# A hybrid decoder step on one core: ScalarE's order in the state-space loop, an unread matmul ahead of each block's output products, and VectorE's order around two projections

## The chip, the cores and the metric

The kernel runs on one core of one Trainium2 chip. The metric is device time in microseconds (us), the median of the runs shown. The profile is of one execution; its times count from its first instruction. The engines are TensorE (PE; its weight loads are PEld), VectorE (DVE), ScalarE (ACT), GpSimd (POOL) and SyncE (SP). Each runs its own queue in order and waits on semaphores. TensorE has two levels of clock, 2.4 GHz (granted share 1.00) and 1.2 GHz (0.50).

## The reference

Two layers run over 288 columns of activations (256 prompt positions and 8 sequences of 4 new tokens), 1024 channels. Layer 0 mixes latent attention with gated linear attention, layer 1 is a state-space layer; after each come a squared-ReLU unit of 4096 and a gated embedding. What matters here:

```python
# layer 1: 64 groups of 16 channels, one complex state of 64 per group
lr = mag * cos(a_im * dt); li = mag * sin(a_im * dt)      # the coefficients
x = associative_scan(s5_combine, ...)                      # over positions
y = Re(C x) + d * n
g = gelu(y)
zg = g @ w_glu
out = zg[..., :D] * sigmoid(zg[..., D:])
# every layer
a = relu(rmsnorm(h, g) @ w_up); h = h + (a * a) @ w_down
```

## The kernel before

The program is written by hand, engine by engine; the order of each engine's instructions is the order of its code, and every dependence is a counted semaphore. A planner (`plan`) gives each group of products a PSUM bank and says how often the bank must have been read (evacuated) before it is written again. "main" groups use banks 0 to 3 in turn, "side" groups 4 to 7. `bank(name)` makes TensorE wait for that.

Weights come as units of 128 x 2048 numbers through a ring of five buffers (SyncE issues them). For most projections a unit is split into a high and a low part in fp32r: ScalarE copies the high part (`hi_unit`, L1354), VectorE subtracts it from the unit (`lo_unit`, L1728), and TensorE does three matmuls for each block of 128 x 128 weights (L774 to L776). The activations are split in the same way (`n_lo` L1732, `gained_hi` L1330, `gained_lo` L1737). Where no split is named, a product is in four-byte floats, and the profile has two rows for each such matmul.

*Start of layer 0's up projection.* `up_first_units` does the first four outputs (two units) for seven of eight blocks, then the sums of squares (L755, L756), then the eighth blocks. ScalarE makes the inverse norms `rs` from the sums (`rsqrt`, L1335 and L1336). VectorE's `up` evacuates an output with ReLU and `rs` (L2036) and then does a unit's low part if one is due; ScalarE squares it (L1504) and does high parts. In the same stretch VectorE computes the coefficients of the state-space layer (`s5_prepare`, L2091 to L2144), for which ScalarE supplies an exponential and two sines (L1553 to L1555); both functions need a table load.

*The state-space loop.* It goes over eight blocks of four groups. For block i, TensorE turns the normed inputs into states' inputs (`inputs`, L1241, 8 matmuls of 72 columns), moves a later block's activations into place (`shifted`, L1177, 4 matmuls of 288 columns on 32 weight columns each), and makes the output (`outputs`: 4 matmuls of 72 columns, L1249, then 8 of 71 that read the states, L1255 and L1256). VectorE norms the moved inputs (`normed_inputs`, L2213), rotates them (L2225, L2226, L2232, L2233), scans (L2241), and rotates the states back (L2247 to L2254). ScalarE copies the sample positions' inputs (`sample_inputs`, L1623) and start states (`sample_states`, L1628), the scan's last state (`last_states`, L1633) and applies the Gelu to the output (`mixed`, L1640, four instructions). VectorE's L2232 waits for L1623; the scan of block i waits for the last state of block i - 2. TensorE runs three blocks of inputs ahead of the outputs. `keep_busy` (L1221) is a matmul of 288 columns whose result nothing reads; four such matmuls stand ahead of the loop.

*The gated unit.* Eight units (`glu0` to `glu7`), each with a value and a gate output, 24 matmuls of 288 columns for each. The Gelu's result is split in two halves of four blocks (`n_hi_half`, L1647, and `n_lo`). For each unit ScalarE does, in order, the high part of the next projection's input and its Square for the output before (`h_parts`), the high part of a unit two ahead, and the sigmoid (L1532 to L1535); VectorE (`gated`) does that unit's low part, the product with the value, the sum into the residual `hT` (L2062), the low part of the next projection's input and, twice, a sum of squares (L1745). Then comes layer 1's up projection.

Of the kernel before, what the change touches and what calls it, by code (L numbers as in the profile page):

```python
# [24 lines left out]
T = TP + TN  # L25
# [84 lines left out]
def plan():  # L110
# [91 lines left out]
    for L in range(2):  # L202
        if L == 1:
# [12 lines left out]
            for i in range(0, 8, 2):  # L216
                for n in (i, i + 1):
                    main(("glu_a", n))
                    main(("glu_g", n))
# [27 lines left out]
def program(nc, ins, outs):  # L247
    g = plan()
    ctx = ExitStack()
    with ctx:  # L250
# [466 lines left out]
        def _(pe):  # L717
# [527 lines left out]
            def outputs(i):  # L1245

                ps = bank(("y5", i))
                for n, blk in enumerate(each_block(i)):
                    pe.matmul(ps[:, J * n:J * n + J], toep[:, blk].rearrange("p i c -> p (i c)"), ustk[:, blk],  # L1249
                              start=n == 0, stop=False, skip_group_check=True)  # L1250
# [42 lines left out]
        def _(act):  # L1293
# [257 lines left out]
            rsqrt(rs[:, :], ("ss", 1))  # L1551
# [4 lines left out]
            table_with_exp_and_ln()  # L1556
            for i in range(6):
# [91 lines left out]
            for i in range(-2, 8):  # L1649
                if i + 2 < 8:  # L1650
                    sample_inputs(i + 2, 0)
                    sample_inputs(i + 2, 1)
                    sample_states(i + 2)
                    last_states(i + 2)
                if i >= 0:
                    mixed(i)
                if i == 4:
                    n_hi_half(0)
                if i == 5:
                    hi_unit(U["glu0"])  # L1660
                if i == 6:
# [38 lines left out]
        def _(dve):  # L1700
# [348 lines left out]
            def gated(base, values, gates, unit_of=None, after=None, normed=False):  # L2049

                for i in range(8):
# [29 lines left out]
            copied(dve, ("ss", 1))  # L2081

            def s5_prepare():
# [17 lines left out]
                up(0, range(0, 1))  # L2101
# [6 lines left out]
                for (pr, pi), (xr, xi) in (((l2r, l2i), (lr, li)), ((l4r, l4i), (l2r, l2i))):  # L2108
# [5 lines left out]
                    if pr is l2r:  # L2114
                        up(0, range(1, 2))
                up(0, range(2, 3))
# [6 lines left out]
                up(0, range(3, 4))  # L2123
# [25 lines left out]
                up(0, range(4, 5))  # L2149
# [134 lines left out]
            lo_half(1, 0)  # L2284
# [3 lines left out]
            lo_half(1, 1)  # L2288
            parts[0] += 2
# [22 lines left out]
            def h_lo_parts(i):  # L2312
                if i:
                    dve.wait_ge(h_gated, 8 + i)
                    if i < 7:
# [180 lines left out]
```

## Time and profile before

| | us |
|---|---|
| median of 3 runs (lowest, highest) | 1099.26 (1097.96, 1101.6) |
| profiled execution, its own time | 1100.49 |
| its span, first to last instruction | 1098.8 |
| TensorE busy | 1043.7 |
| VectorE busy | 551.4 |
| ScalarE busy | 414.5 |

The mean granted clock of the span is 0.946. Times of single rows are starts from the beginning of the span, then lengths. A row for several instructions (x16) runs from the first one's start to the last one's end, and the end of a matmul lies beyond the start of the next one, so distances between starts tell what one costs. In square brackets stands the idle time of the engine ahead of the row and what ended it.

### The profile page before, as it was taken

What the parts mean: (1) busy time and instruction counts of PE and PEld (TensorE: products, weight loads), DVE (VectorE), ACT (ScalarE), POOL (GpSimd) and SP (SyncE); (2) the same over time, 40 slices, a digit from 0 to 9 for tenths busy, and PEclk for the clock granted to TensorE, in tenths of its full rate; (3) what the DMA queues carried; (4) which work ended last, traced back from release to release, by engine and by line L of the source; (5) the groups of instructions that cost most, each with busy time, mean ns of one, the idle gap of its engine ahead of it and who ended that gap; (6) DMA issues with size and microseconds to landing.
All of it is one profiled execution on the core that took longest, in us unless ns stands there. A gap on an engine that the chain in (4) does not pass through costs nothing.

```text
span 1098.8 us, 16432 instructions
## 1 busy us (share of the span) xinstructions
PE 1043.7 (95%) x6342; PEld 872.5 (79%) x6342; DVE 551.4 (50%) x965; ACT 414.5 (38%) x711; POOL 138.1 (13%) x236
## 2 busy tenths in 40 slices
PE   6998979999999969999999999999999999999997
PEld 5997536556665537889987777778999999999997
DVE  4441675556445234398451002349665675634454
ACT  6423343343123113357341001633456555533343
POOL 3441000000014303000031001850000000000000
PEclk9998978999789979999999999999589999999999
DMA  7447001211225423434432343031034444433341
GB/s 293 163 164 294 28 1 30 76 36 34 77 92 171 152 78 125 154 129 178 154 138 98 148 153 152 2 148 55 1 137 154 154 156 174 171 153 154 154 153 44
DMA packets 33758, 135.26 MB, mean 123 GB/s; under 512 B 5257, under 2 KB 16777, under 8 KB 21010
## 3 DMA queue, kind: packets, MB, share of 16 engines
q1 hardware_dynamic: 26786, 116.71, 29.1%
q0 software_dynamic: 6896, 17.51, 4.8%
q8 instruction: 50, 0.82, 0.3%
q14 instruction: 26, 0.21, 0.1%
HBM read 130.04 MB, written 4.17 MB: 122 GB/s over the span
## 4 chain that ended last, share of the span: by engine, by line
PE 77%; DVE 11%; ACT 5%; issue 4%; POOLq 1%; DMA 1%; POOL 1%; DVEq 0%; ACTq 0%
PE ps L805 17%; PE ps L774 12%; PE ps L775 12%; PE ps L776 11%; PE ps L965 8%; DVE ring_split L1728 2%; PE ps L870 1%; PE ps L968 1%; PE ps L1241 1%; POOLq L609 1%; PE ps L1030 1%; PE ps L1249 1%; PE ps L1256 1%; PE ps L1255 1%; ACT glu_hi_split L1354 1%
## 5 line engine op out<-in xcount | busy, mean ns | idle before, releaser
L965 PE MATMUL ps<-arena 128*128 128x512 f32 x256 | 147.3, 667 | 0.0
L805 PE MATMUL ps<-arena,ring 128*128 128x288 f32 x512 | 124.3, 406 | 0.0
L805 PEld LDWEIGHTS ps<-arena,ring 128*128 128x128 f32 x512 | 97.2, 190 | 26.8
L968 PEld LDWEIGHTS ps<-arena 128*128 128x128 f32 x256 | 51.0, 199 | 66.2 <-issue 66.2
L774 PE MATMUL ps<-nhi_split,hi_split 128*128 128x288 f32 x320 | 95.2, 298 | 1.7 <-DVE up_lo_split L1737 1.6
L776 PE MATMUL ps<-nhi_split,ring_split 128*128 128x288 f32 x320 | 94.1, 294 | 0.0
L1728 DVE TENSOR_TENSOR ring_split<-ring,hi_split 128x2048 fp32r<-128x2048 f32 x36 | 82.2, 2286 | 23.0 <-ACT hi_split L1354 23.0
L1861 DVE TENSOR_REDUCE arena<-arena 128x8 f32<-128x512 f32 x64 | 43.5, 684 | 78.6 <-ACT arena L1429 78.6
L774 PE MATMUL ps<-up_nhi_split,up_hi_split 128*128 128x288 f32 x256 | 76.6, 299 | 4.4 <-DVE ring_split L1728 2.4
L1354 ACT ACTIVATE hi_split<-ring 128x2048 fp32r<-128x2048 f32 x36 | 68.7, 1910 | 31.4 <-PE ps L776 22.7
L2030 DVE TENSOR_TENSOR hT<-hT,ps 128x288 f32<-128x288 f32 x24 | 10.9, 453 | 132.9 <-PE ps L805 100.8
L774 PE MATMUL ps<-a2hi_split,hi_split 128*128 128x288 f32 x256 | 75.8, 296 | 0.0
L775 PE MATMUL ps<-up_lo_split,up_hi_split 128*128 128x288 f32 x256 | 75.5, 295 | 0.0
L775 PE MATMUL ps<-up_lo_split,hi_split 128*128 128x288 f32 x256 | 75.5, 295 | 0.0
L775 PE MATMUL ps<-a2lo_split,hi_split 128*128 128x288 f32 x256 | 75.5, 295 | 0.0
L776 PE MATMUL ps<-up_nhi_split,ring_split 128*128 128x288 f32 x256 | 75.3, 294 | 0.0
L776 PE MATMUL ps<-a2hi_split,ring_split 128*128 128x288 f32 x256 | 75.3, 294 | 0.0
L1429 ACT ACTIVATE arena<-ps 128x512 f32<-128x512 f32 x64 | 38.0, 595 | 97.3 <-PE ps L965 93.7
L805 PE MATMUL ps<-nT,ring 128*128 128x288 f32 x256 | 63.7, 406 | 0.6 <-DVE nT L2025 0.6
L1325 ACT ACTIVATE sq<-hT 128x288 f32<-128x288 f32 x48 | 20.7, 436 | 113.4 <-DVE hT L2030 63.4
L774 PEld LDWEIGHTS ps<-nhi_split,hi_split 128*128 128x128 f32 x320 | 60.0, 187 | 2.2 <-DVE up_lo_split L1737 1.9
L776 PEld LDWEIGHTS ps<-nhi_split,ring_split 128*128 128x128 f32 x320 | 60.3, 188 | 0.0
(377 smaller groups left out, 2343.2 us busy)
## 6 DMA issues: line engine op xcount, KB each, us to landing
ring<-in_stream SPq DMA_DIRECT2D x97, 1024.0 KB, 4.9
arena<-in_ckvT SPq DMA_DIRECT2D x64, 128.0 KB, 2.0
arena<-in_ckv POOLq DMA_DIRECT2D x49, 128.0 KB, 2.6
arena<-in_wu POOLq DMA_DIRECT2D x1, 2176.0 KB, 10.2
arena<-in_s POOLq DMA_DIRECT2D x4, 512.0 KB, 3.8
out_gla_s<-arena POOLq DMA_DIRECT2D x4, 512.0 KB, 2.9
arena<-in_ckv SPq DMA_DIRECT2D x15, 128.0 KB, 2.3
hT<-in_x SPq DMA_DIRECT2D x2, 576.0 KB, 4.5
```

The lines of the kernel that those rows point to most:

```text
L609: return pool.value_load(table[0:1, n:n + 1], min_val=0, max_val=POOL - 1)
L774: pe.matmul(ps[:, 0:T], wh[:, k, col:col + P], xh, start=first and k == which[0], stop=False)
L775: pe.matmul(ps[:, 0:T], wh[:, k, col:col + P], xl, start=False, stop=False)
L776: mm = pe.matmul(ps[:, 0:T], wl[:, k, col:col + P], xh, start=False, stop=last and k == which[-1])
L805: mm = pe.matmul(ps[base:base + m, 0:T], wv[:, k, col:col + m], rhs(k), start=first and k == 0, stop=last and k == blocks - 1)
L965: mm = pe.matmul(ps[:, :], pages[:, p % 4, j, k], wuk[:, k], start=k == 0, stop=k == KB - 1)
L968: mm = pe.matmul(sc[:, 32 * j:32 * j + 32], pages[:, p % 4, j, k], qabs[:, k, b], start=False, stop=j == 1 and k == KB - 1, skip_group_che ...
L1325: act.activation(sq3[:, slot], h3[:, b], ACT.Square).then_inc(sq_ready, 1)
L1354: act.activation(hi_part(v)[:, :], ring[SPLITS[v] % RING][:, :], ACT.Copy).then_inc(hi_ready, 1)
L1429: act.activation(ksq[:, n % 2].rearrange("p h n -> p (h n)"), ps[:, :], ACT.Square).then_inc(bank_of(name), 1)
L1728: V.tensor_tensor(lo_parts[slot][:, :], ring[slot][:, :], as_whole(hi_part(v)[:, :]), ALU.subtract).then_inc(unit_split, 1)
L1861: V.tensor_reduce(ssq[:, (k + j) * NS + b], ksq[:, j], AX.X, ALU.add).then_inc(ksum_ready, 1)
```

## The change

The planner's order of `glu_a` and `glu_g` is written in another way and is the same. On TensorE, each block's `outputs` begins, behind the wait for the bank, with one `keep_busy` matmul into the bank that the products then overwrite; and of the gated unit, unit 0 alone is done in two halves, where units 0 and 1 took turns by halves. On ScalarE, the inverse norms of layer 0's up projection come behind the exponential and the sines; in the loop, `last_states` of a block comes one turn later, behind the next block's inputs. On VectorE, the wait for the inverse norms and the first five evacuations of the up projection come behind the chain of coefficients, where they were ahead of it and in it; unit 1 of the gated unit gets its low part as a whole, behind the split of the Gelu's second half; and in `gated` the low part of the next projection's input and the sum of squares stand ahead of the product, where they stood behind the sum.

```diff
             def outputs(i):
 
                 ps = bank(("y5", i))
+                keep_busy(ps[:, 0:T], 1)
...
-            for i in range(2):
-                pe.wait_ge(glu_first, i + 1)
-                glu_pieces(i, 0, 4, split_wait(2) if i == 0 else None)
-            for i in range(2):
-                split_unit(f"glu{i}")
-                glu_pieces(i, 4, 8, split_wait(2) if i == 0 else None)
-            for i in range(2, 8):
+            pe.wait_ge(glu_first, 1)
+            glu_pieces(0, 0, 4, split_wait(2))
+            split_unit("glu0")
+            glu_pieces(0, 4, 8, split_wait(2))
+            for i in range(1, 8):
                 split_unit(f"glu{i}")
                 glu_pieces(i, 0, 8)
...
-            rsqrt(rs[:, :], ("ss", 1))
             act.wait_ge(s5_angle, 1)
...
             table_with_exp_and_ln()
+            rsqrt(rs[:, :], ("ss", 1))
...
-            for i in range(-2, 8):
-                if i + 2 < 8:
-                    sample_inputs(i + 2, 0)
-                    sample_inputs(i + 2, 1)
-                    sample_states(i + 2)
-                    last_states(i + 2)
-                if i >= 0:
-                    mixed(i)
-                if i == 4:
+            for i in range(10):
+                if i < 8:
+                    sample_inputs(i, 0)
+                    sample_inputs(i, 1)
+                    sample_states(i)
+                if 1 <= i < 9:
+                    last_states(i - 1)
+                if i >= 2:
+                    mixed(i - 2)
+                if i == 6:
                     n_hi_half(0)
...
                     if unit_of:
                         lo_unit(unit_of(i))
+                    if between:
+                        between(i)
                     ps = result(dve, values[i])
...
             add_squares(1, 2)
-            copied(dve, ("ss", 1))
...
-                up(0, range(4, 5))
+                copied(dve, ("ss", 1))
+                up(0, range(0, 5))
...
-            lo_half(1, 0)
             lo_half(0, 1)
             for b in range(4, DB):
                 n_lo(2, b, glu_nhi)
-            lo_half(1, 1)
-            parts[0] += 2
+            parts[0] += 1
+            lo_unit(U["glu1"])
...
-            gated(8, [("glu_a", i) for i in range(8)], [("glu_g", i) for i in range(8)], unit_of=lambda i: U[f"glu{i}"] + 2, after=h_lo_parts)
-            for b in (6, 7):
-                dve.wait_ge(h_gated, 8 + b + 1)
-                gained_lo(3, b, prm("g_mlp1"), to=up1_lo)
+            gated(8, [("glu_a", i) for i in range(8)], [("glu_g", i) for i in range(8)], unit_of=lambda i: U[f"glu{i}"] + 2, between=h_lo_parts)
+            dve.wait_ge(h_gated, 16)
+            gained_lo(3, 7, prm("g_mlp1"), to=up1_lo)
```

Left out are the single evacuations `up(0, range(0, 1))` to `up(0, range(3, 4))`, which go from their places in the chain of `s5_prepare`. Line numbers of the changed kernel are one to five lower or higher than before in most places.

VectorE at the end of the chain of coefficients, before (L2036 is an evacuation of the up projection, L1728 a unit's low part):

```order
L2125 TENSOR_SCALAR arena<-arena 128x32
L2091 TENSOR_TENSOR tmp<-arena,par 128x32 x2
L2091 TENSOR_TENSOR arena<-tmp 128x32
L2091 TENSOR_TENSOR arena<-arena 128x32
L2091 TENSOR_TENSOR tmp<-arena,par 128x32 x2
L2091 TENSOR_TENSOR tmp<-tmp 128x32
L2091 TENSOR_TENSOR arena<-tmp,arena 128x32
L2091 TENSOR_TENSOR arena<-arena 128x512 x2
L2036 SCALAR_TENSOR_TENSOR arena<-ps,rs 128x288
L1728 TENSOR_TENSOR ring_split<-ring,up_hi_split 128x2048
```

and with the change (L2035 and L1727 are the same two):

```order
L2091 TENSOR_TENSOR tmp<-arena,par 128x32 x2
L2091 TENSOR_TENSOR tmp<-tmp 128x32
L2091 TENSOR_TENSOR arena<-tmp,arena 128x32
L2091 TENSOR_TENSOR arena<-arena 128x512 x2
L2035 SCALAR_TENSOR_TENSOR arena<-ps,rs 128x288 x3
L1727 TENSOR_TENSOR ring_split<-ring,up_hi_split 128x2048
L2035 SCALAR_TENSOR_TENSOR arena<-ps,rs 128x288 x2
L1727 TENSOR_TENSOR ring_split<-ring,up_hi_split 128x2048
L2091 TENSOR_TENSOR arena<-arena 128x512 x3
```

The first five evacuations, of which the first four stood further up in the chain, now follow it in one piece.

TensorE at the output of block 2 in the loop, before:

```order
L1241 MATMUL ps<-arena 128x72 x8
L1249 MATMUL ps<-arena 128x72 x4
L1255 MATMUL ps<-arena 128x71
L1256 MATMUL ps<-arena 128x71
L1255 MATMUL ps<-arena 128x71
```

and with the change:

```order
L1240 MATMUL ps<-arena 128x72 x8
L1220 MATMUL ps<-hT,const 128x288
L1249 MATMUL ps<-arena 128x72 x4
L1255 MATMUL ps<-arena 128x71
L1256 MATMUL ps<-arena 128x71
L1255 MATMUL ps<-arena 128x71
```

The matmul of L1220 (`keep_busy`) stands between the inputs of block 5 and the output of block 2, and so at each of the eight blocks.

VectorE in the gated unit, the first two turns, before (L1728 low part of a unit, L2060 product, L2062 sum, L1737 low part of the next projection's input):

```order
L2060 TENSOR_TENSOR tmp<-tmp,ps 128x288
L2062 TENSOR_TENSOR hT<-hT,tmp 128x288
L1728 TENSOR_TENSOR ring_split<-ring,glu_hi_split 128x2048
L2060 TENSOR_TENSOR tmp<-tmp,ps 128x288
L2062 TENSOR_TENSOR hT<-hT,tmp 128x288
L1737 SCALAR_TENSOR_TENSOR up_lo_split<-hT,par,nhi_split 128x288
L1728 TENSOR_TENSOR ring_split<-ring,glu_hi_split 128x2048
L2060 TENSOR_TENSOR tmp<-tmp,ps 128x288
```

and with the change (L1727, L2061, L2063 and L1736):

```order
L2061 TENSOR_TENSOR tmp<-tmp,ps 128x288
L2063 TENSOR_TENSOR hT<-hT,tmp 128x288
L1727 TENSOR_TENSOR ring_split<-ring,glu_hi_split 128x2048
L1736 SCALAR_TENSOR_TENSOR up_lo_split<-hT,par,nhi_split 128x288
L2061 TENSOR_TENSOR tmp<-tmp,ps 128x288
L2063 TENSOR_TENSOR hT<-hT,tmp 128x288
L1727 TENSOR_TENSOR ring_split<-ring,glu_hi_split 128x2048
L1736 SCALAR_TENSOR_TENSOR up_lo_split<-hT,par,nhi_split 128x288
```

The low part of the next projection's input went from behind the sum to the place between the unit's low part and the product.

## Rows read from the trace of the kernel before

**Rows 1.** The page: busy time by engine (us, share of the span, instructions).

```profile
PE 1043.7 (95%) x6342; PEld 872.5 (79%) x6342; DVE 551.4 (50%) x965; ACT 414.5 (38%) x711; POOL 138.1 (13%) x236
```

**Rows 2.** TensorE in order of time, from 460: start, us, what [idle before].

```profile
462.02 0.37 PE L774 MATMUL ps<-up_nhi_split,up_hi_split 128*128 128x288 f32 x1 [1.48 <-DVE arena L2036]
```

**Rows 3.** TensorE's waits, 455 to 500: us in total, times, longest.

```profile
PE ps L774 <- DVE ring_split L1728: 2.4, 3, 1.7
PE ps L774 <- DVE arena L2036: 2.0, 2, 1.5
```

**Rows 4.** VectorE in order of time, 459 to 476.

```profile
459.99 0.42 DVE L2091 TENSOR_TENSOR arena<-par,arena 128x32 f32<-128x32 f32 x2 [10.81 <-ACT rs L1336]
...
461.42 0.45 DVE L2036 SCALAR_TENSOR_TENSOR arena<-ps,rs 128x288 f32<-128x288 f32 x1
463.47 0.19 DVE L2091 TENSOR_TENSOR arena<-arena 128x32 f32<-128x32 f32 x1 [1.59 <-ACT arena L1555]
...
473.86 1.42 DVE L2091 TENSOR_TENSOR arena<-arena 128x512 f32<-128x512 f32 x2
```

**Rows 5.** By stretch: us, busy by engine (instructions), granted clock, DMA.

```profile
738.00:755.00 17.00, 17.00 (x162) 13.93 (x159) 15.82 (x39) 3.45 (x15) 0.00 (x0) 1.00 0.44 182
...
764.60:797.50 32.90, 32.90 (x157) 32.90 (x157) 24.29 (x54) 15.32 (x39) 0.00 (x0) 0.50 0.00 0
797.50:802.20 4.70, 4.70 (x21) 4.70 (x21) 3.31 (x7) 4.14 (x9) 0.00 (x0) 0.50 0.00 0
802.20:852.00 49.80, 49.80 (x376) 49.80 (x375) 30.41 (x39) 30.01 (x46) 1.62 (x3) 1.00 0.45 161
```

**Rows 6.** TensorE in order of time, 734 to 776 (a four-byte matmul is two rows).

```profile
735.55 1.62 PE L1221 MATMUL ps<-hT,const 128*128 128x288 f32 x6
...
749.73 1.11 PE L1249 MATMUL ps<-arena 128*128 128x72 f32 x8
...
752.46 1.95 PE L1241 MATMUL ps<-arena 128*128 128x72 f32 x16
754.34 0.69 PE L1177 MATMUL ps<-hT,const 128*32 128x288 f32 x8
...
762.20 1.11 PE L1249 MATMUL ps<-arena 128*128 128x72 f32 x8 [1.08 <-DVE arena L2213]
...
765.18 3.62 PE L1241 MATMUL ps<-arena 128*128 128x72 f32 x16
...
773.72 3.62 PE L1241 MATMUL ps<-arena 128*128 128x72 f32 x16
```

**Rows 7.** ScalarE in order of time, Gelu of block 4.

```profile
782.49 1.68 ACT L1640 ACTIVATE nT<-ps 32x288 f32<-32x288 f32 x4 [3.59 <-PE ps L1256]
```

**Rows 8.** VectorE in order of time, 765 to 791.

```profile
765.92 1.26 DVE L2241 TENSOR_TENSOR_SCAN const<-arena,const 128x256 f32<-128x256 f32 x2
...
771.31 1.26 DVE L2241 TENSOR_TENSOR_SCAN const<-arena,const 128x256 f32<-128x256 f32 x2
...
785.91 0.42 DVE L2232 TENSOR_TENSOR const<-const,tmp 128x256 f32<-128x256 f32 x1 [4.62 <-ACT arena L1623]
...
787.25 1.27 DVE L2241 TENSOR_TENSOR_SCAN const<-arena,const 128x256 f32<-128x256 f32 x2
...
790.22 0.41 DVE L2254 TENSOR_TENSOR arena<-sq 128x252 f32<-128x252 f32 x1
```

**Rows 9.** VectorE in order of time, in the gated unit.

```profile
814.65 2.29 DVE L1728 TENSOR_TENSOR ring_split<-ring,glu_hi_split 128x2048 fp32r<-128x2048 f32 x1 [2.74 <-ACT glu_hi_split L1354]
...
817.72 0.51 DVE L1737 SCALAR_TENSOR_TENSOR up_lo_split<-hT,par,nhi_split 128x288 fp32r<-128x288 f32 x1
820.54 2.29 DVE L1728 TENSOR_TENSOR ring_split<-ring,glu_hi_split 128x2048 fp32r<-128x2048 f32 x1 [2.31 <-ACT glu_hi_split L1354]
...
835.83 0.75 DVE L1745 TENSOR_TENSOR sq<-sq 128x576 f32<-128x576 f32 x1
```

**Rows 10.** TensorE in order of time, at the next projection's wait.

```profile
855.09 0.40 PE L774 MATMUL ps<-nhi_split,hi_split 128*128 128x288 f32 x1 [1.63 <-DVE up_lo_split L1737]
```

More of the change, by code:

```diff
@@ L215, in plan @@
                     turn += 1
[L216 to L219, printed above, removed]
+            for n in range(8):
+                main(("glu_a", n))
+                main(("glu_g", n))
         side(("ss", 1 + 3 * L))
@@ L1647, in n_hi_half @@
                     act.activation(glu_nhi[:, b], n3[:, b], ACT.Copy).then_inc(n_hi, 1)
-            for i in range(-2, 8):
-                if i + 2 < 8:
-                    sample_inputs(i + 2, 0)
-                    sample_inputs(i + 2, 1)
-                    sample_states(i + 2)
-                    last_states(i + 2)
-                if i >= 0:
-                    mixed(i)
-                if i == 4:
+            for i in range(10):
[8 more added lines that the diff above has]
+                if i == 6:
                     n_hi_half(0)
-                if i == 5:
+                if i == 7:
                     hi_unit(U["glu0"])
-                if i == 6:
+                if i == 8:
                     hi_unit(U["glu1"])
@@ L2047, in up_split, with gated @@
                     V.tensor_tensor(a2lo[:, i - 1], a2[:, i - 1], as_whole(a2hi[:, i - 1]), ALU.subtract).then_inc(a_split, 1)
-            def gated(base, values, gates, unit_of=None, after=None, normed=False):
+            def gated(base, values, gates, unit_of=None, between=None, after=None, normed=False):
                 for i in range(8):
@@ L2100, in s5_prepare @@
                 V.tensor_scalar(cf(2), cf(2), 3.1415925, -3.1415925, ALU.min, ALU.max).then_inc(s5_angle, 1)
-                up(0, range(0, 1))
                 dve.wait_ge(s5_sin, 3)
@@ L2113, in s5_prepare @@
                     tt(pi, t0, t0, ALU.add)
-                    if pr is l2r:
-                        up(0, range(1, 2))
-                up(0, range(2, 3))
                 for i, (x, s) in enumerate(((l4r, 1.0), (l4i, -1.0), (l4i, 1.0), (l4r, 1.0))):
@@ L2122, in s5_prepare @@
                 tt(cf(13), t0, t1, ALU.add)
-                up(0, range(3, 4))
                 link(V.reciprocal(cf(13), cf(13)))
@@ L2314, in h_lo_parts @@
                     dve.wait_ge(h_gated, 8 + i)
-                    if i < 7:
-                        gained_lo(3, i - 1, prm("g_mlp1"), to=up1_lo)
+                    gained_lo(3, i - 1, prm("g_mlp1"), to=up1_lo)
                 if i in (4, 6):
                     add_squares(4, i // 2 - 2)
-            gated(8, [("glu_a", i) for i in range(8)], [("glu_g", i) for i in range(8)], unit_of=lambda i: U[f"glu{i}"] + 2, after=h_lo_parts)
-            for b in (6, 7):
-                dve.wait_ge(h_gated, 8 + b + 1)
-                gained_lo(3, b, prm("g_mlp1"), to=up1_lo)
+            gated(8, [("glu_a", i) for i in range(8)], [("glu_g", i) for i in range(8)], unit_of=lambda i: U[f"glu{i}"] + 2, between=h_lo_parts)
+            dve.wait_ge(h_gated, 16)
+            gained_lo(3, 7, prm("g_mlp1"), to=up1_lo)
             add_squares(4, 2)
```

## Prediction

> **What bounds the kernel now.** I read the page first, then a table by stretch, then the order of time on each engine around the three places that the diff touches. TensorE is busy for 95% of the span [rows 1], so a change pays only where it waits, where it runs at the lower clock, or where it does work that nobody needs. The change touches three such places.
>
> First, the start of layer 0's up projection. TensorE waits there for VectorE five times, 4.4 us in all: twice for an evacuation of a bank, three times for a split unit [rows 2, 3]. VectorE is late because it stands still for 10.81 us before that, waiting for the row of inverse norms, with its coefficient chain for the state-space layer queued behind that wait [rows 4].
>
> Second, the state-space loop. Up to 755 us the granted clock is 1.00 (2.4 GHz); from 764.6 to 797.5 it is 0.50 (1.2 GHz), while TensorE has no gap at all [rows 5]. What it does there are products of 72 and 71 columns. The last matmuls of 288 columns before the fall are those of L1177 at 754.34; after them come products of 72 columns with waits between them, the longest 1.08 us [rows 6]. The clock comes back at 802.2, 4.6 us after the gated unit's matmuls of 288 columns have begun [rows 5]. So in this trace 32.9 us of gapless narrow products did not raise the clock, and wide ones did. At the lower clock TensorE sets the pace of the loop: ScalarE waits 3.59 us for it [rows 7], then ScalarE's next copy comes late and VectorE waits 4.62 us for that [rows 8].
>
> Third, the gated unit. TensorE has no wait in 802.2 to 852 (376 matmuls, 0.132 us each) [rows 5], but beside it a ring of ScalarE (high part of a unit, Square) and VectorE (low part, product, sum) turns once per unit in 5.89 us [rows 9], not far under the 48 x 0.133 = 6.4 us of TensorE.
>
> **The change part by part.**
>
> *The up projection's start.* VectorE's chain now runs ahead of the wait for the norms. It can begin when the wait did, at 459.99 - 10.81 = 449.18. Its first piece took from 459.99 to 461.42 and ScalarE's table loads and sines took until 463.47, together 3.48 us; the one evacuation between them (461.42) lay inside the wait for ScalarE, so nothing comes off. From 463.47 to the end of the two products of 512 columns at 473.86 + 1.42 = 475.28 are 11.81 us, of which three evacuations (0.45 each, 0.37 as the queue overlaps them) and one unit's low part (2.29, 2.2 overlapped) leave: 8.5 us [rows 4, 9]. So the chain ends at 449.18 + 3.48 + 8.5 = 461.2. The norms' two activations are not late for moving behind the sines: by the same shift ScalarE is through with those and a table load some 6 us before 459.9, when the norms come now. The first evacuation then ends near 461.7 against 461.87 now, so of the first wait of 1.48 some 1.2 stays. The next four evacuations follow at once instead of being spread to 475.7, and the low parts of the next units come before 470. TensorE needs 3.2 us for an output; nothing that I find is late next. Gain 4.4 - 1.2 = **3.2 us**; bounds 0 (if the chain is late by as much again) and 4.4.
>
> *The unread matmul.* L1221 is the same instruction: six rows (two per matmul) take 1.62 us to the end of the last, 0.54 for each of three matmuls; where the next follows before the end, a little less, so I put 0.49 us at 2.4 GHz, and twice that, 0.97, at 1.2 [rows 6]. It stands behind the wait for the bank, ahead of the four L1249 products, so it fills no wait for a bank, but it does fill the wait for VectorE's states when there is one. Eight cost 3.9 us of TensorE's time at 2.4 GHz, 7.8 at 1.2. A block takes TensorE 2.73 for its output (749.73 to 752.46) and 1.88 for the inputs of a later one (752.46 to 754.34) at 2.4 GHz; with the 0.49 it is 5.1 us against VectorE's 5.39 per block (765.92 to 771.31) [rows 6, 8]. So the matmul is hidden as long as the clock holds. At 1.2 GHz a block takes 8.54 (765.18 to 773.72), with the 0.97 it is 9.5, all of it on the path [rows 6].
>
> What is it worth? No row shows this loop with a wide matmul in each block after 755. The nearest rows are the loop's own start: from 738 to 755, with L1177's wide matmuls in each turn, the clock stays at 1.00 [rows 5, 6]. I take that end: the clock holds through most of the loop. Then VectorE paces it. From the scan at 771.31 two more turns of at most 5.39 give 782.1 for the last scan (now 787.25, behind the 4.62 wait); from there to the end of the last states it is 790.22 + 0.41 - 787.25 = 3.4, and the products that read them take under 2.0: 787.5 instead of 797.5, **10.0 us** earlier [rows 5, 8]. The other end is below, as a rival.
>
> The Trainium skill, in "TensorE: Matmul & The Clock Gate", section "Why this matters for your kernels", says that keeping the array from idle gaps between bursts is what keeps the clock. The trace agrees only in part: the largest gap before the fall is 1.08 us, and later a stretch without a gap stays at 0.50 [rows 5, 6]. By that rule alone the eight matmuls would buy nothing, as the loop had no long gaps to fill; the sum would be that of the first rival.
>
> *ScalarE's order in the loop.* The copy of the last state (L1633), which waits for the scan, moves behind the next block's inputs, so the Gelu of a finished block no longer queues behind the scan that runs meanwhile. ScalarE issues the same instructions. Alone this costs nothing: the scan two blocks on needs that copy, over 5 us later. It removes waits of under 1 us for VectorE, which I count inside the 10.0.
>
> *The gated unit.* TensorE does unit 0 in two halves and unit 1 whole, where both were halved: 24 matmuls (3.2 us at full clock) cover the split of the second half of the Gelu's result instead of 48. That costs between 0 and 3.2; I take 0, because what TensorE lost there it would otherwise lose later, waiting for the ring. The cost is in VectorE's order: its low part of the next projection's input (L1737, 0.43 as spaced) moves from behind the sum into the ring, ahead of the product, and so does the sum of squares (0.75, twice; now it delays ScalarE's Square by nearly that, so it changes little) [rows 9]. A turn grows to 6.3 us. Now seven turns, two of them longer by the 0.75, take 7 x 5.89 + 1.5 = 42.7; with 6.3 they take 45.6. Its start moves with the loop's end, perhaps 1 us closer because unit 0 is whole earlier. On the other side the low part of block 6 now comes before the last sum, so TensorE's wait of 1.63 us for it [rows 10] ends relatively 0.5 sooner. Sum: 2.9 - 1 - 0.5 = **1.4 us** lost. What TensorE gains by starting the gated unit at full clock (21 matmuls in 4.7 us now, 2.8 at full [rows 5]) it only spends waiting for this ring: its wait before block 6 grows to some 4 us, and the clock may fall there for a while. For that and for a short fall at the end of the loop, where the inputs are done and TensorE waits for VectorE, I put 0.5 (bounds 0 and 3).
>
> **Sum.** -3.2 - 10.0 + 1.4 + 0.5 = -11.3 us. The profiled execution took 1100.49 (span 1098.8), which gives 1089.2; the median of the three runs is 1.2 lower, so I say **1088 us**.
>
> **The rivals.**
>
> *The clock falls anyway (slower).* Place: L1249's products, blocks 3 to 7. If the unread matmuls don't hold the clock, then five of them at 0.97 and three at 0.49 lie on TensorE's gapless chain: 6.3 us. With the ring's 1.4 and the up projection's -3.2 that is +4.5: 1103.8. It decides when the clock stays at 1.2 GHz from about block 3 to the gated unit. For it: the chain there is gapless and the clock did not rise by being busy. Against it: each block now holds a wide matmul, as in the stretch that kept the clock.
>
> *The clock holds for a part.* After the last inputs TensorE has only 3.2 us of work in a turn of 5.4 and waits again; if it falls there for the last three blocks, each costs up to 1 us over VectorE's turn and the tail 2 more. With the same sum otherwise: 1088 + 5 = 1093.
>
> *The ring doesn't bind.* If gate and sum overlap better than I add them up, the wait before block 6 stays at 1.6 or vanishes: another 3 us, 1085.
>
> **Numbers.** Forecast (1085.5 to 1091) 0.60, clock for a part (1091 to 1096) 0.14, ring not binding (under 1085.5) 0.08, clock falls 0.18, of which half ends within 0.3% because the first gain pays for it. A measurement of this kernel can tell 0.3%, 3.3 us, from no change. The range leaves out the slower cases: 1084 to 1096 holds 0.80. Faster 0.82, same 0.11, slower 0.07.
>
> **What would show it.** Up projection: VectorE's chain starts near 449, the wait of 10.81 shrinks below 1, and L774's waits between 460 and 490 shrink from 4.4 to about 1.2. Loop: granted clock at or near 1.00 from 755 to the gated unit (all of it some 3 us earlier), scans every 5.4 us, no wait of VectorE for ScalarE over 1 us, and a loop that ends 10 us earlier besides the shift. Gated unit: turns of 6.3 us, and a wait of about 4 us for L1737 at the next projection's start. It is wrong if the clock reads 0.50 through the last five blocks, or if the ring turns slower than 7 us.

## The result, and the profile after

The changed kernel takes 1093.78 us (median of 20 executions, 1089.33 to 1100.32), the one before 1099.07 beside it (20, 1094.13 to 1101.6). The ratio is 0.9953, 95% interval [0.9938, 0.9968]: 5.3 us faster (3.5 to 6.8), where 11.3 were forecast. The sign held, and so did the wide range (1084 to 1096); the time lies above the forecast's own band (1085.5 to 1091), and the size did not hold.

Page of the changed kernel, busy time of each engine (answers [rows 1]):

```profile
span 1092.0 us, 16459 instructions
...
PE 1039.1 (95%) x6358; PEld 866.6 (79%) x6358; DVE 551.0 (50%) x964; ACT 414.4 (38%) x711; POOL 138.3 (13%) x236
```

**Start of the up projection.** First TensorE's waits between 446 and 500 us (us in total, times, longest), then VectorE there in order of time (start, us, what):

```profile
PE ps L773 <- DVE arena L2035: 1.2, 1, 1.2
```

```profile
450.80 0.45 DVE L2029 TENSOR_TENSOR hT<-hT,ps 128x288 f32<-128x288 f32 x1 [0.20 <-PE ps L804]
...
453.03 0.41 DVE L2091 TENSOR_TENSOR arena<-par,arena 128x32 f32<-128x32 f32 x2
...
456.50 0.19 DVE L2091 TENSOR_TENSOR arena<-arena 128x32 f32<-128x32 f32 x1 [1.96 <-ACT arena L1552]
...
463.61 1.42 DVE L2091 TENSOR_TENSOR arena<-arena 128x512 f32<-128x512 f32 x2
465.06 1.19 DVE L2035 SCALAR_TENSOR_TENSOR arena<-ps,rs 128x288 f32<-128x288 f32 x3
467.83 2.29 DVE L1727 TENSOR_TENSOR ring_split<-ring,up_hi_split 128x2048 fp32r<-128x2048 f32 x1 [1.59 <-ACT up_hi_split L1352]
```

The wait of 10.81 us of [rows 4] is gone, the chain starts at once at 453.03 and is through at 465.03, and of TensorE's five waits of 4.4 us [rows 3] one of 1.2 is left.

**Loop and gated unit.** Table by stretch of the changed kernel (length, TensorE's busy time and instructions, granted clock, DMA share, GB/s), then TensorE there in order of time, then VectorE, then ScalarE (answers [rows 5 to 10]):

```profile
743.20:782.50 39.30, 36.86 (x315) 1.00 0.05 19
782.60:792.80 10.20, 10.20 (x45) 0.50 0.01 2
792.90:847.40 54.50, 51.97 (x390) 1.00 0.47 166
847.40:850.90 3.50, 3.50 (x17) 0.51 0.00 0
```

```profile
755.63 0.75 PE L1220 MATMUL ps<-hT,const 128*128 128x288 f32 x2 [0.40 <-DVE arena L2209]
...
761.02 0.75 PE L1220 MATMUL ps<-hT,const 128*128 128x288 f32 x2 [0.22 <-DVE arena L2209]
...
780.70 0.41 PE L1255 MATMUL ps<-arena 128*128 128x71 f32 x2 [1.81 <-DVE arena L2250]
...
783.47 1.82 PE L1249 MATMUL ps<-arena 128*128 128x72 f32 x8
...
788.45 0.59 PE L773 MATMUL ps<-glu_nhi_split,glu_hi_split 128*128 128x288 f32 x1
...
846.77 0.40 PE L773 MATMUL ps<-nhi_split,hi_split 128*128 128x288 f32 x1 [2.53 <-DVE up_lo_split L1736]
```

```profile
743.17 1.27 DVE L2237 TENSOR_TENSOR_SCAN const<-arena,const 128x256 f32<-128x256 f32 x2
...
759.35 1.26 DVE L2237 TENSOR_TENSOR_SCAN const<-arena,const 128x256 f32<-128x256 f32 x2
764.74 1.26 DVE L2237 TENSOR_TENSOR_SCAN const<-arena,const 128x256 f32<-128x256 f32 x2
...
780.47 1.26 DVE L2237 TENSOR_TENSOR_SCAN const<-arena,const 128x256 f32<-128x256 f32 x2
...
801.54 0.46 DVE L2063 TENSOR_TENSOR hT<-hT,tmp 128x288 f32<-128x288 f32 x1
807.86 0.46 DVE L2063 TENSOR_TENSOR hT<-hT,tmp 128x288 f32<-128x288 f32 x1
...
847.11 0.46 DVE L2063 TENSOR_TENSOR hT<-hT,tmp 128x288 f32<-128x288 f32 x1
```

```profile
685.73 0.50 ACT L1333 ACTIVATE rs<-ps,eps 128x288 f32<-128x288 f32 x1
...
858.32 0.50 ACT L1333 ACTIVATE rs<-ps,eps 128x288 f32<-128x288 f32 x1 [6.24 <-PE ps L755]
```

The clock holds until 782.6, falls in block 6 after TensorE's wait of 1.81 us, and is back at 792.8. The scans come every 5.39 us, the last two 5.17. The gated unit's ring turns in 6.32 us (801.54 to 807.86), its first sum to its last take 45.57, and the wait of 1.63 us of [rows 10] has become 2.53, with a short fall of the clock behind it. Much of this looks like the forecast, though the clock falls ahead of the gated unit and the wait there was put at about 4 us. Why, then, only half of the gain?

### The profile page after: what moved, and what is told of

Its sections match the earlier page's. It is cut to its first block, busy times and chain, and to the rows that moved or that the text cites. A ratio compares the mean times of both kernels' runs of the same rounds, so it can differ in the third digit from the quotient of the medians.

```text
span 1092.0 us, 16459 instructions
## 1 busy us (share of the span) xinstructions
PE 1039.1 (95%) x6358; PEld 866.6 (79%) x6358; DVE 551.0 (50%) x964; ACT 414.4 (38%) x711; POOL 138.3 (13%) x236
## 4 chain that ended last, share of the span: by engine, by line
PE 75%; DVE 11%; ACT 7%; issue 4%; POOLq 1%; DMA 1%; POOL 1%; DVEq 0%; ACTq 0%
PE ps L804 17%; PE ps L773 12%; PE ps L774 11%; PE ps L775 11%; PE ps L964 8%; PE ps L967 1%; PE ps L869 1%; ACT glu_hi_split L1352 1%; PE ps L1029 1%; POOLq L608 1%; PE ps L1072 1%; ACT arena L1587 1%; PE ps L875 1%; DVE const L2237 1%; DVE sq L2243 1%
## 5 line engine op out<-in xcount | busy, mean ns | idle before, releaser
L964 PE MATMUL ps<-arena 128*128 128x512 f32 x256 | 150.1, 678 | 0.0
L1727 DVE TENSOR_TENSOR ring_split<-ring,hi_split 128x2048 fp32r<-128x2048 f32 x36 | 82.2, 2287 | 23.4 <-ACT hi_split L1352 23.4
```

The costliest lines, as they stand in the source:

```text
L964: mm = pe.matmul(ps[:, :], pages[:, p % 4, j, k], wuk[:, k], start=k == 0, stop=k == KB - 1)
L1727: V.tensor_tensor(lo_parts[slot][:, :], ring[slot][:, :], as_whole(hi_part(v)[:, :]), ALU.subtract).then_inc(unit_split, 1)
```

## Where the other half went: a second profile of the kernel before

The rows fix five marks in any trace: VectorE's last sum ahead of the up projection (here 450.80), two calculations of norms on ScalarE (685.73, 858.32), the first and the last scan (743.17, 780.47), and the gated unit's first matmul (788.45). The forecast reckoned from one execution of before. The marks of that one that [rows 1 to 10] do not hold:

```profile
446.87 0.46 DVE L2030 TENSOR_TENSOR hT<-hT,ps 128x288 f32<-128x288 f32 x1 [0.20 <-PE ps L805]
...
743.48 1.27 DVE L2241 TENSOR_TENSOR_SCAN const<-arena,const 128x256 f32<-128x256 f32 x2
```

```profile
797.56 0.59 PE L774 MATMUL ps<-glu_nhi_split,glu_hi_split 128*128 128x288 f32 x1
```

**e8_before_again**, the same kernel unchanged (no edit).

> The kernel before, unchanged, for a second profile. Theory P: its loop falls early (21.2 us after the first scan, a loop of 43.8 us) in some executions and late (about 35, a loop of 39.2) in others, and the stage ahead of the up projection ends between 446 and 453 us. If this one has 43 to 44 us again, the early fall is its usual case and the gain that is missing lies elsewhere.

Measured: 1097.0 us. VectorE's marks and waits, then ScalarE's, then TensorE's last wide matmuls and a wait in the loop with its first gated matmul, and the table by stretch:

```profile
448.87 0.46 DVE L2030 TENSOR_TENSOR hT<-hT,ps 128x288 f32<-128x288 f32 x1 [0.20 <-PE ps L805]
...
745.49 1.27 DVE L2241 TENSOR_TENSOR_SCAN const<-arena,const 128x256 f32<-128x256 f32 x2
...
761.20 0.42 DVE L2232 TENSOR_TENSOR const<-const,tmp 128x256 f32<-128x256 f32 x1 [0.79 <-ACT arena L1623]
...
783.31 0.43 DVE L2232 TENSOR_TENSOR const<-const,tmp 128x256 f32<-128x256 f32 x1 [0.91 <-ACT arena L1623]
...
784.65 1.27 DVE L2241 TENSOR_TENSOR_SCAN const<-arena,const 128x256 f32<-128x256 f32 x2
```

```profile
757.58 0.22 ACT L1633 ACTIVATE const<-const 128x8 f32<-128x8 f32 x1 [3.32 <-DVE const L2241]
757.81 1.28 ACT L1640 ACT_TABLE_LOAD   x1
759.11 1.68 ACT L1640 ACTIVATE nT<-ps 32x288 f32<-32x288 f32 x4
760.81 0.28 ACT L1623 ACTIVATE arena<-ps 128x32 f32<-128x32 f32 x2
...
779.78 0.22 ACT L1633 ACTIVATE const<-const 128x8 f32<-128x8 f32 x1 [2.80 <-DVE const L2241]
...
781.48 1.42 ACT L1647 ACTIVATE glu_nhi_split<-nT 128x288 fp32r<-128x288 f32 x4
782.93 0.28 ACT L1623 ACTIVATE arena<-ps 128x32 f32<-128x32 f32 x2
...
860.81 0.50 ACT L1335 ACTIVATE rs<-ps,eps 128x288 f32<-128x288 f32 x1 [6.01 <-PE ps L756]
```

```profile
756.36 0.69 PE L1177 MATMUL ps<-hT,const 128*32 128x288 f32 x8
...
764.21 1.11 PE L1249 MATMUL ps<-arena 128*128 128x72 f32 x8 [1.08 <-DVE arena L2213]
...
793.40 0.59 PE L774 MATMUL ps<-glu_nhi_split,glu_hi_split 128*128 128x288 f32 x1
```

```profile
745.50:766.70 21.20, 18.92 (x172) 1.00 0.09 36
766.70:780.50 13.80, 12.14 (x108) 1.00 0.00 1
780.60:797.50 16.90, 14.42 (x66) 0.50 0.00 0
```

Up to 21.2 us after the first scan the two executions do the same, down to the wait of 1.08 us of [rows 6]. There the clock falls in the first (764.6 - 743.48), but not in the second, where it holds to 35.1. The loop, first scan to last, takes 787.25 - 743.48 = 43.77 us in the one and 39.16 in the other. At the same time the stage ahead, which nobody touched, ended 2.0 us earlier in the first (446.87 against 448.87). A long loop and an early start made a total that looked usual. **e13_before_third** and **e16_before_fourth** (no edit) settle which is the usual one:

> The kernel before, unchanged, for a third profile. In the first its loop fell to half clock 21.2 us after the first scan and took 43.8 us, in the second at 35.1 and took 39.2. By the sums of the stages a late fall gives 1094 to 1100, depending on the stage ahead of the up projection, and an early one 1100 to 1107; over 90 of its 96 times so far lie under 1105, most of them at 1096 to 1100. So a late fall is the usual case: a loop of 39.2 us here. A loop of 43 us or more speaks for the early one.

> The kernel before for a fourth profile, with the same two cases: late fall and a loop of 39.2 us (usual), or early fall and 43 us or more.

Measured: 1099.67 and 1098.52 us, a fall at 35.1 and 35.0 us and a loop of 39.19 and 39.18 us: three of four late. The mean granted clock of an execution tells more. With ScalarE's old order it is 0.946 or less in the profiles with an early fall (before, e2, e5, e11) and 0.951 or more in those with a late one. Of 89 executions of before that were timed beside the experiments, 26 have 0.946 or less, 53 have 0.951 or more, and 10 lie between. So the late fall is the usual case, as far as this mean can tell, and the early one is not rare. (Of the 96 times that e13's text counts, 83 lie under 1105 us, and not over 90.)

**e1_after_again** is the changed kernel for a second time (no edit):

> The changed kernel once more, for a second profile and more times. Between VectorE's last low part ahead of the up projection's chain and the norms' row of the last projection the kernel before took 444.58 to 865.13, 420.55 us, and the changed one 448.51 to 858.32, 409.81 us: 10.7 less, where the medians differ by 5.3 only. Theory A (the stage ahead): the touched stretch again takes 409 to 411 us, and what is missing lies ahead of 448 us, in a stretch that the change doesn't touch, which again ends 3 to 5 us later than 444.6. Theory B (the touched stretch varies): this execution's loop or gated unit has the clock at 0.50 earlier or for longer than the 782.6 to 792.8 of the first profile, and the touched stretch takes 413 us or more, while its start is anywhere between 443 and 449. The time: 1093 to 1095 as the median either way.

Measured: 1093.01 (12 executions), ratio 0.9945 [0.9916, 0.9974]. Its stage ahead ended at 446.41, 4.4 us earlier than in the first trace; the loop took 37.30 again, with the clock falling at 39.2 us. So theory A is right on the touched stretch, which is the same in both traces, and wrong on the stage ahead, which isn't later by a rule; theory B is wrong for both traces. Two of the changed kernel's 32 executions (1100.32 and 1100.05 us, mean clock 0.946) have no trace. The stage ahead ended anywhere between 446.41 and 452.94 in the 18 profiles of all kernels. What varied besides was the loop of the kernel *before*.

The ledger of the second profile of before against the first of after, mark to mark:

| stretch | before | after | difference | forecast |
|---|---|---|---|---|
| last sum to norms (up and down projection) | 239.23 | 234.93 | -4.30 | -3.2 |
| norms to first scan | 57.39 | 57.44 | +0.05 | 0 |
| first to last scan | 39.16 | 37.30 | -1.86 | -10.0 with the next |
| last scan to gated unit | 8.75 | 7.98 | -0.77 | |
| gated unit to norms | 67.41 | 69.87 | +2.46 | +1.4 and +0.5 |
| norms to end | 234.5 | 233.7 | -0.8 | 0 |

The sum is -5.2, beside the measured 5.3. (The last stretch varies by itself, 233.7 to 235.9 in the four profiles of before; without it the sum is -4.4.) Against the first profile of before the two loop rows would read -6.47 and -2.33, 8.8 together: the forecast's 10.0 met the execution that it was worked out from.

## Experiments: one part at a time

In the table, "fall" is the time from the first scan to the next fall of the granted clock to 0.50, "loop" first to last scan, "rest" the span from the last sum ahead of the up projection to the end, which leaves out the varying stage but holds the last stretch, which varies too. Ratios are to before on the same chip.

| run | parts in it | median us (executions) | ratio [95%] | fall | loop | rest |
|---|---|---|---|---|---|---|
| before, 1st profile | none | 1099.07 (20) | 1 | 21.2 | 43.8 | 651.9 |
| e8, e13, e16 | none | single times | | 35.0 to 35.1 | 39.2 | 645.7 to 647.9 |
| after, e1 | all | 1093.78 (20), 1093.01 (12) | 0.9953 [0.9938, 0.9968], 0.9945 [0.9916, 0.9974] | 39.4, 39.2 | 37.3 | 641.2, 641.6 |
| e2 | up | 1102.36 (12) | 1.0035 [1.0013, 1.0057] | 18.9 | 45.9 | 650.3 |
| e5 | up, 2 matmuls | 1102.79 (12) | 1.0030 [1.0001, 1.0059] | 19.0 | 46.7 | 649.9 |
| e11 | up, 8 matmuls | 1108.54 (6) | 1.0079 [1.0058, 1.0100] | 18.9 | 48.7 | 655.5 |
| e7 | 8 matmuls | 1098.49 (12) | 0.9988 [0.9955, 1.0021] | 38.4 | 39.2 | 646.2 |
| e9 | ScalarE's order | 1096.80 (12) | 0.9970 [0.9945, 0.9994] | 14.7 | 46.2 | 655.1 |
| e15 | ScalarE's order | single time | | 31.6 | 37.3 | 644.8 |
| e10 | up, ScalarE's order | 1092.14 (11) | 0.9941 [0.9923, 0.9959] | 32.7 | 37.3 | 639.3 |
| e6 | all but the matmuls | 1092.56 (12) | 0.9947 [0.9917, 0.9977] | 32.6 | 37.3 | 642.0 |
| e3 | all but the gated order | 1091.13 (8) | 0.9929 [0.9904, 0.9954] | 39.4 | 37.3 | 638.8 |
| e12 | e3, 3 more matmuls | 1090.79 (6) | 0.9918 [0.9895, 0.9941] | none in the loop | 37.3 | 637.3 |
| e4, e14 | gated order | 1109.36 (6), 1102.13 (10) | 1.0101 [1.0067, 1.0136], 1.0030 [1.0003, 1.0058] | 34.9, 35.0 | 39.2 | 648.1, 648.2 |

**e2_up_only.** The new start alone, with ScalarE's inverse norms behind the sines as in the change (VectorE's lines, shortened):

```
-            copied(dve, ("ss", 1))          # VectorE, ahead of s5_prepare
...
+                copied(dve, ("ss", 1))      # behind the coefficient chain
+                up(0, range(0, 5))
```

> The kernel before with only the start of the up projection changed (VectorE's coefficient chain ahead of its wait for the norms, ScalarE's sines ahead of the norms' activations). The prediction's step: 3.2 us faster, a ratio of 0.9971, and TensorE's waits between 460 and 490 us after VectorE down from 4.4 to 1.2. Rival: the 3.2 us only move the phase of what follows and the state-space loop waits for VectorE's coefficients or the norms instead: 0 to 1 us faster, a ratio of 0.999 or more.

Its own stretch is 4.3 us shorter here too (452.94 to 687.86), and yet the kernel is 3.7 us slower. The loop now always meets the early fall (table by stretch):

```profile
745.30:764.10 18.80, 16.51 (x151) 1.00 0.10 40
764.10:805.10 41.00, 41.00 (x191) 0.50 0.00 0
```

Both theories of this run missed. The up projection's gain is real, but the loop that begins 4.3 us earlier loses the clock at 18.9 to 19.0 us in all three profiles with the new start and ScalarE's old order (e2, e5, e11), where before lost it early, at 21.2 us, in one of four. All 30 executions of these three kernels have a mean clock of 0.946 or less. "Earlier" is meant against the stage ahead and not the start of the span: e8's loop began at 745.49 and e2's at 745.28. In all 18 profiles the first scan stands at a nearly fixed distance behind the last rise of the clock ahead of the loop (at 409 to 416 us), some 333.6 us with the old start and 329.3 with the new one. That this distance decides where the clock falls was not tested. The Trainium skill, in "TensorE: Matmul & The Clock Gate", section "Part 1: The HAM clock gate (the "warmup" mystery)", says that the gate's decisions run free of the kernel's start, so that the same kernel differs from run to run; the two profiles of before agree in so far as they differ (21.2 and 35.1 us behind the same rows); no run here shows the reason.

**e5_two_matmuls** and **e11_up_and_matmul.** To e2's edit, the unread matmul in blocks 1 and 2 (e5) or in all eight (e11):

```
                 ps = bank(("y5", i))
+                if i in (1, 2):             # e11: without this line
+                    keep_busy(ps[:, 0:T], 1)
```

> The kernel before with the up projection's new start, and the unread matmul in two of the eight blocks only, 1 and 2, where TensorE waits 0.90 and 1.08 us for VectorE, so that both lie in those waits. With the new start alone the median was 1102.36, and in its trace the clock fell 18.9 us after the loop's first scan and the loop took 45.9 us from the first scan to the last (43.8 in the profile of before, which fell at 21.2). Theory P (the place of the fall): the new start moves the loop so that the clock always falls at this thin spot in blocks 1 and 2; with the spot filled it falls late or not at all, the loop takes 37 to 40 us, and the time is 1094 to 1097. Theory Q (the clock needs a wide matmul in every block): two of eight give two eighths of the gain at most, the clock is at 0.50 from about 25 us after the first scan, the loop takes 43 us or more and the time is 1100 or more.

> The up projection's new start and all eight unread matmuls, with ScalarE's order and the gated unit's order of before. With two of the eight the clock still fell 19.0 us after the first scan and the loop took 46.7 us: those two stood behind the waits for the banks, not in them. Theory S: eight do no better at this spot, 1101 to 1104, a loop of 45 to 47 us. The prediction's step (a wide matmul in each block holds the clock): a fall at 32 us or later, a loop of 39 to 40 us, 1093 to 1096.

TensorE in order of time in e11, then its table by stretch:

```profile
762.23 1.17 PE L1221 MATMUL ps<-hT,const 128*128 128x288 f32 x2 [1.08 <-DVE arena L2209]
```

```profile
743.50:762.40 18.90, 17.41 (x155) 1.00 0.10 39
762.40:810.20 47.80, 47.80 (x208) 0.50 0.00 1
```

Theory P of e5 was wrong in its premise: the matmul stands behind the wait of 1.08 us and leaves it as it is. Theory Q's time came (1102.79), but e11 takes its reason away, and 1108.54 lies above both cases of e11. With eight matmuls the clock falls at the same place and most are paid at half clock: from the last sum to the last projection's norms e11 takes 421.91 us and e2 415.66, 6.25 us more, where the rival "the clock falls anyway" had priced them at 6.3. This is the prediction's step tested by itself, and it fails: a wide matmul in each block does not hold the clock here.

**e7_matmul_only.** before and the line `keep_busy(ps[:, 0:T], 1)` in all blocks.

> The kernel before with the unread matmuls alone. The prediction's step: the loop's 10.0 us less 0.5, 1089 to 1090. Theory P: before's loop does not always fall early (in the trace with the gated unit's order alone the same loop fell at 34.9 us after its first scan and took 39.2 us), so of the loop's time there are 2 to 4 us to be had: 1095 to 1097, with a loop of 37 to 38 us in this trace. If the matmuls do not hold the clock here: 1099 or more.

Nearest to the last case, and no difference that shows (0.9988); the fall moves from 35 to 38.4 us and the loop stays at 39.2. One of its 12 executions is over 1104 us, against 8 of the 29 of before beside it, so whether the matmul makes the early fall rarer stays open. **e6_no_matmul** takes that one line out of the changed kernel:

> The changed kernel without the unread matmuls. Theory P: the loop begins where it does with the new start alone, so the clock falls some 19 us after the first scan and the loop takes 44 to 46 us in place of 37.3; the time is 1100 to 1102, that is, the matmuls are worth 7 to 8 us here. Theory R (the parts simply add, and the loop of before mostly takes about 39 us): the matmuls are worth some 2 us, 1095 to 1096.

Both theories missed, P by far: without the matmuls the loop is 37.3 us all the same, and 1092.56 is no worse than the changed kernel's 1093.01 and 1093.78. By the traces (642.0 against 641.2 and 641.6) the eight matmuls are worth 0.4 to 0.8 us.

**e9_order_only, e15_order_only_again, e10_up_and_order.** ScalarE's order alone, then with the new start:

```
-            for i in range(-2, 8):
...
-                    last_states(i + 2)
+            for i in range(10):
...
+                if 1 <= i < 9:
+                    last_states(i - 1)
```

> The kernel before with ScalarE's order in the loop alone. Theory S (ScalarE's order is what the loop gains): without the unread matmuls the changed kernel's loop took the same 37.3 us, and TensorE's waits there, 0.90, 0.31 and 1.08 us in before, were 0.90, 0 and 0.70; so here too the clock holds past 21 us after the first scan in every execution, the loop takes 37.3 us against 39.2 (late fall) and 43.8 (early fall) in the two profiles of before, and the median is 2 to 4 us under before, 1095 to 1097, with no execution over 1102. Theory R (the order is free and gains nothing, as the prediction had it): 1098 to 1099, a loop of 39 or 44 us, with executions at 1104 to 1111 as before has them.

> The kernel before with ScalarE's order in the loop alone, for a second profile. The first fell at 14.7 us after the first scan, took 46.2 us, and was the slowest of 12 executions (1108.4, median 1096.8). If the usual case is that of the changed kernel, this one falls after 32 us and the loop takes 37.3 us: 1093 to 1098. If the order alone does not hold the clock, the loop is again above 43 us.

> The up projection's new start and ScalarE's order, without the unread matmuls and with the gated unit's order of before. Theory S: all of the gain lies in these two parts: 4.3 us less up to the loop, 37.3 us of loop, and a stretch behind it that is 2 to 2.5 us shorter than in the changed kernel, 1090 to 1091.5. If the unread matmuls are worth anything at all, 1092 or more.

e10's median, 1092.14, falls just into the second case, by an amount that its interval can't tell; its trace (639.3) lies with e3's (638.8), so nearly all of the gain is in these two parts. e15 came as expected of the usual case (1096.89, a loop of 37.3). e9's median is the one of theory S (1096.80), but its profile caught the slowest of its 12 executions (1108.4): the clock fell at 14.7 us. So the order alone makes the loop 1.9 us shorter, but does not always hold the clock; with the new start it held past 32 us in all six profiles (after, e1, e3, e6, e10, e12), and none of the 23 times of e10 and e6 is over 1098.1. Where the 1.9 us come from is in the rows of e8: VectorE waits 0.79 and 0.91 us for ScalarE's copy of the samples (L1623). That copy stands behind the Gelu, and the Gelu behind the copy of the last state (L1633), which waits for the scan (3.32 and 2.80 us, until 757.58 and 779.78). In these two turns a table load (1.28) and the high part of the Gelu's result (L1647, 1.42) come on top, and the copy is late. In the changed kernel the samples' copy comes ahead of these, VectorE has no such wait behind the first scan, and TensorE's waits of 0.90, 0.31 and 1.08 us are 0.40, 0 and 0.22 with the matmul and 0.90, 0 and 0.70 without it (e6).

**e4_gate_only, e14_gate_only_again, e3_no_gate.** The gated unit's order alone (one line of it is shown; TensorE's halves go with it), and the changed kernel without it:

```
-            gated(8, ..., unit_of=lambda i: U[f"glu{i}"] + 2, after=h_lo_parts)
+            gated(8, ..., unit_of=lambda i: U[f"glu{i}"] + 2, between=h_lo_parts)
```

> The kernel before with only the gated unit's order changed (TensorE's halves and VectorE's low part inside the ring). The prediction's step: ring turns of 6.3 us in place of 5.89, 1.4 us slower, a ratio of 1.0013, as the half clock at the gated unit's start hides a part of the ring. Rival C: 3 us slower or more, a ratio of 1.0027 or above. Rival D: no difference.

> The kernel before with only the gated unit's order changed, once more: its median was 1109.4, while its trace (1099.0) had a loop of 39.2 us and 79.2 us behind it, some 2.5 us more than the second profile of before had there. If the order alone costs what the stages say, 2 to 3 us, most executions are at 1098 to 1102. If its executions mostly have the early fall of the clock, as the median says, this trace has a loop of 43 us or more and a time of 1105 to 1111, and the order has no cost of its own beyond the 2 to 3 us that the trace can show.

> The changed kernel with the gated unit's order of before (TensorE halves units 0 and 1 again, VectorE's low part of the next projection stands behind the sum again). The prediction's step: the new order costs 1.4 us, so this is 1 to 2 us faster than the changed kernel, about 1092. Rival C: the order costs 3 us or more, since the gated unit's matmuls now run at full clock and the slower ring paces them: 1089 to 1091, ring turns of 5.9 us in place of 6.32, and the stretch from the first to the last sum 42.7 us in place of 45.6. Rival D: the order of the halves covers the Gelu's split and nothing else, no difference within 1 us.

Both traces of the order alone have 2.5 us more behind the last scan than e8 (79.2 against 76.7, to the second row of those norms), and e3 has 2.4 to 2.7 less than the two of after (76.0 against 78.4 and 78.7). So the order costs 2.5 us, between the prediction's 1.4 and rival C's 3. e14's 1.0030 agrees; the first measurement's +10.7 us does not. Five of e4's six executions, at 1106 to 1113 us, have a mean clock of 0.937 to 0.943, as do three of e14's ten (0.941 to 0.943); by the figures of before that is an early fall, and both traces (1099.01 and 1098.83 us, 0.951) are of the late case. So most of the 10.7 us is the early fall and not the order; why five of six met it stays open.

**e12_no_gate_late.** e3, and more unread matmuls ahead of the wait in block 6:

```
-                keep_busy(ps[:, 0:T], 1)
+                keep_busy(ps[:, 0:T], {5: 2, 6: 3}.get(i, 1))
```

> The changed kernel with the gated unit's order of before, and with two unread matmuls in block 5 and three in block 6 in place of one. They lie ahead of TensorE's wait of 1.8 us in block 6, after which the clock fell at 39.4 us in both profiles of the changed kernel and stayed low into the gated unit's first matmuls. If that fall costs time: the clock stays at 1.00 into the gated unit, and the stretch from the last scan to the norms of the last projection is 2 to 3 us shorter than 75.99, a median of 1088 to 1089. If VectorE's ring or the split sets the time there anyway: 1091, within 0.5 us of the same without them (1091.1).

TensorE in order of time, and the table by stretch:

```profile
778.77 1.67 PE L1221 MATMUL ps<-hT,const 128*128 128x288 f32 x6
...
781.68 0.41 PE L1256 MATMUL ps<-arena 128*128 128x71 f32 x2 [0.39 <-DVE arena L2251]
```

```profile
744.00:793.00 49.00, 47.97 (x396) 1.00 0.04 16
```

The wait of 1.8 us is 0.39, and the clock stays at 1.00 through the whole loop: here the matmuls stand *ahead* of the wait and fill it. Whether the shorter wait keeps the clock, or the wide matmuls themselves, was not told apart. It gains 1.5 us against e3 in the trace, between the run's two cases; the medians (1090.79 and 1091.13) cannot tell them apart. Ratio 0.9918 to before: of the kernels run this is the fastest, with e3, 2 to 3 us under the changed one.

## Why the prediction was wrong

- **The loop, -10.0 us: the step that failed.** "The clock holds through most of the loop" was true of the result, but of three of the four profiles of before as well: 10.0 us was the distance to one execution, in which the clock fell at 21.2 us. In the other three it fell at 35, and against e8 the loop with its last products shrank by 1.86 + 0.77 = 2.6 us. The term was mis-sized by 7.4 us.
- **The unread matmul as the cause: wrong.** Alone it gains nothing that e7 can show, with the new start alone it costs 6.2 us (e11 against e2), and the loop is as short without it (e6). The step rested on the stretch 738 to 755, where wide matmuls and a held clock stood side by side [rows 5, 6]; that they went together was no proof. In e8 the last wide matmuls ahead of the gated unit are those at 756.36, and the clock stays at 1.00 until 780.6.
- **ScalarE's order, "alone this costs nothing", counted inside the 10.0: wrong.** Two waits of VectorE for L1623 were worth 1.9 us, and together with the new start this order avoids the early fall in all six profiles.
- **The up projection, -3.2:** measured -4.30. The waits shrank by 3.3, as worked out; the other 1.0 us has no idle row. I suspect that each of the four waits also cost the overlap of one matmul with the next; not tested. That this shift could move the place where the clock falls was not thought of; alone it turned the gain into a loss of 3.7 us.
- **The gated unit, +1.4 and +0.5:** measured +2.46. The ring went from 42.7 to 45.57 us (forecast 45.6), its start came 0.63 closer instead of 1, and the end came no sooner but 0.23 later, behind the fall at 847.4.
- **The rivals.** "The clock falls anyway" is what e11 shows, without ScalarE's order. "Holds for a part" describes the changed kernel's trace, and its 1093 meets the median by luck: it took the missing 5 us from the last three blocks, not from the execution that was compared with.

## What to carry to other kernels

A granted clock that falls in a stretch of short waits is one draw: take a second profile of the same kernel and compare stage by stage before pricing such a fall, even if the total agrees with the median, since two departures can cancel. A filler matmul fills only a wait that it stands ahead of (e12 against e11); look at which instruction waits and put it in front, or remove the wait at the engine that causes it. A stage that ends earlier shifts everything behind it, so the gain of one part alone may have the other sign.

## What the hardware did that was not expected

The same instructions with the same gaps up to 21.2 us after the first scan were followed by a fall of the clock in one profile of before and by 14 more microseconds at 1.00 in three. Each fall in a loop came in a wait of TensorE for VectorE or at most 2.4 us behind its end: a wait of 0.90 us in e9, 1.08 in before, e2, e5 and e11, 1.66 to 2.82 in the others; but e8, e13 and e16 passed the same 0.90 and 1.08 at 1.00. And once at 0.50 the clock stayed there through 47.8 us in which TensorE had no gap (e11, with five of the unread matmuls in it); after a fall in the loop it came back in every profile only in the gated unit.
